# A mixture-of-experts block: the last quarter of each expert's inner columns takes both up matrices from one ring piece

## What was changed

In the last chunk (512 inner columns) the two stages `w1` and `w3` become one stage `w13`. A piece of the ring now holds two 128-row blocks of depth of both matrices (512 columns each) in place of four blocks of one; it is filled by two transfers of 512 KB, and its semaphore counts 32. The moving operand is 256 columns wide, 128 of each matrix, so that each stationary operand of that chunk is loaded once and not twice. The sums of both matrices lie in banks 0 and 1, side by side; ScalarE and VectorE read them with strides, both only after the whole stage. The turning of the chunk before stands in the middle of the stage. An expert still has 42 pieces.

```diff
--- before.py
+++ after.py
@@ -472,6 +472,10 @@
         def parts(c):
             return range(4) if c < WCHUNKS - 1 else range(2)
 
+        def joint(c):
+
+            return c == WCHUNKS - 1
+
         def half(s):
             return ring[:, s * SLOT // 2:(s + 1) * SLOT // 2]
 
@@ -479,7 +483,8 @@
 
             order = []
             for i, c in enumerate(chunks):
-                order += [("w1", c, b) for b in parts(c)] + [("w3", c, b) for b in parts(c)]
+                order += [("w13", c, b) for b in range(4)] if joint(c) else \
+                    [("w1", c, b) for b in parts(c)] + [("w3", c, b) for b in parts(c)]
                 if i:
                     order += [("w2", chunks[i - 1], b) for b in parts(chunks[i - 1])]
             return order + [("w2", chunks[-1], b) for b in parts(chunks[-1])]
@@ -502,20 +507,37 @@
         def moe_slot(u, n):
             return ((pieces_before(u) if type(u) is int else 0) + n + 4) % HALVES
 
+        def landings(kind):
+
+            return 32 if kind == "w13" else 16
+
+        def landed(order, n, s):
+
+            return sum(landings(k) for at, (k, c, b) in enumerate(order[:n + 1]) if moe_slot(0, at) == s)
+
         def slot_fills(u, n):
 
+            s = moe_slot(u, n)
             if type(u) is int:
-                return ((pieces_before(u) + n) // HALVES + 1) * 16
-            return (u - 1) * 48 + (n // HALVES + 1) * 16
+                before = [piece for _, c in PLAN[:u] for piece in stream(c)]
+                return landed(before + stream(chunks_of(u)), len(before) + n, s)
+            fixed = [piece for _, c in PLAN for piece in stream(c)]
+            each = landed(stream(WHOLE), NPIECE - 1, s)
+            return (u - 1) * each + (landed(fixed, len(fixed) - 1, s) - EXPERTS * each + landed(stream(WHOLE), n, s))
 
         def done_at(u, kind, c):
 
+            kind = "w13" if joint(c) and kind != "w2" else kind
             return pieces_before(u) + max(n for n, (k, cc, b) in enumerate(stream(chunks_of(u))) if (k, cc) == (kind, c)) + 1
 
         assert pieces_before(STATIC) == EXPERTS * NPIECE and chunks_before(STATIC) == 4 * EXPERTS
 
         def width(c):
             return WC // 4 if c < WCHUNKS - 1 else WC // 8
+
+        def both_halves(b, m):
+
+            return psum[b][:, 0:m * 2 * P].rearrange("p (g a n) -> p g a n", a=2, n=P)
 
         def groups(u):
             return GROUPS[PLAN[u][0]] if type(u) is int and u < STATIC else 4
@@ -607,17 +629,19 @@
                             sp.wait_ge(*when(*L.noted("released", held[s // 2], ("bank_full0", "-"))))
                     else:
                         sp.wait_ge(moe_used, pieces_before(u) + (n - HALVES + 1))
+                    if kind == "w13":
+                        dst = half(s).rearrange("p (k a n) -> p k a n", k=2, a=2)
+                        for a, we in enumerate((w1e, w3e)):
+                            sp.dma_start(dst[:, :, a, :], we[:, 2 * b:2 * b + 2, c * WC:c * WC + WC // 2])\
+                                .then_inc(moe_slot_full[s], 16)
+                        continue
                     if kind == "w2":
                         dst = half(s).rearrange("p (q n) -> p q n", q=2)
                         src = w2e[:, 8 * c + 2 * b:8 * c + 2 * b + 2, :]
                     else:
                         we = w1e if kind == "w1" else w3e
-                        if c < WCHUNKS - 1:
-                            dst = half(s).rearrange("p (k n) -> p k n", k=2)
-                            src = we[:, 2 * b:2 * b + 2, c * WC:(c + 1) * WC]
-                        else:
-                            dst = half(s).rearrange("p (k n) -> p k n", k=4)
-                            src = we[:, 4 * b:4 * b + 4, c * WC:c * WC + WC // 2]
+                        dst = half(s).rearrange("p (k n) -> p k n", k=2)
+                        src = we[:, 2 * b:2 * b + 2, c * WC:(c + 1) * WC]
                     sp.dma_start(dst, src).then_inc(moe_slot_full[s], 16)
 
             for s in range(2, NSLOT):
@@ -1373,6 +1397,22 @@
                                              (at + n == 512 or g == G - 1) and nk * b + k == DT - 1)
                         ins.then_inc(moe_used, 1)
 
+                def up_both(c, bs):
+
+                    n = width(c)
+                    for b in bs:
+                        w = piece("w13", c, b).rearrange("p (k a n) -> p k a n", k=2, a=2)
+                        for g in range(G):
+                            at = g * 2 * n % 512
+                            o = psum[g * 2 * n // 512][:, at:at + 2 * n].rearrange("p (a n) -> p a n", a=2)
+                            for k in range(2):
+                                for j in range(4):
+                                    ins = mm(o[GROUP * j:GROUP * (j + 1)],
+                                             hg[:, 2 * b + k, GROUP * g:GROUP * (g + 1)], w[:, k, :, j * n:(j + 1) * n],
+                                             at == 0 and b == 0 and k == 0,
+                                             (at + 2 * n == 512 or g == G - 1) and 2 * b + k == DT - 1)
+                        ins.then_inc(moe_used, 1)
+
                 def gate_up(i):
                     if i:
                         pe.wait_ge(moe_silu_ready, at0 + i)
@@ -1432,6 +1472,12 @@
                         down(i - 2)
                     if i == mid + 1:
                         turn_spread()
+                    if joint(cs[i]):
+                        pe.wait_ge(moe_silu_ready, at0 + i)
+                        up_both(cs[i], (0, 1))
+                        turn_hidden(i - 1)
+                        up_both(cs[i], (2, 3))
+                        continue
                     gate_up(i)
                     turn_hidden(i - 1)
                     lin_up(i)
@@ -1441,6 +1487,7 @@
                 turn_hidden(n - 1)
                 if type(u) is int and u + 1 < STATIC:
                     pe.wait_ge(moe_silu_ready, at0 + n)
+                    pe.wait_ge(moe_hid_ready, at0 + n)
                     gather(u + 1)
                 down(n - 1)
 
@@ -1804,6 +1851,13 @@
                     act.wait_ge(moe_used, done_at(u, "w1", cs[i]))
                     if i or not (type(u) is int and u == 0):
                         act.wait_ge(moe_turned, at0 + i)
+                    if joint(cs[i]):
+                        for b in range((G + 1) // 2):
+                            m = min(2, G - 2 * b)
+                            ins = fn(hid[:, b * 256:b * 256 + m * P].rearrange("p (g n) -> p g n", n=P),
+                                     both_halves(b, m)[:, :, 0, :], ACT.Silu)
+                        ins.then_inc(moe_silu_ready, 1)
+                        return
                     two_banks(hid, 0, G * width(cs[i]), ACT.Silu).then_inc(moe_silu_ready, 1)
 
                 def turned(i):
@@ -2573,6 +2627,13 @@
                 def multiply(i):
                     dve.wait_ge(moe_used, done_at(u, "w3", cs[i]))
                     dve.wait_ge(moe_silu_ready, at0 + (i + 1))
+                    if joint(cs[i]):
+                        for b in range((G + 1) // 2):
+                            m = min(2, G - 2 * b)
+                            x = hid[:, b * 256:b * 256 + m * P].rearrange("p (g n) -> p g n", n=P)
+                            ins = v.tensor_tensor(x, x, both_halves(b, m)[:, :, 1, :], ALU.mult)
+                        ins.then_inc(moe_hid_ready, 1)
+                        return
                     n = G * width(cs[i])
                     for at in range(0, n, 512):
                         to = min(n, at + 512)
```

## What the kernel has to compute

```python
D_MODEL = 1024; SEQ = 256; N_EXPERTS = 8; TOP_K = 2; EXPERT_FF = 3584

def expert_block(args):
    tok, e = args
    xb = h[tok]
    hid = jax.nn.silu(xb @ w_gate[e]) * (xb @ w_up[e])
    return hid @ w_down[e]
```

## Baseline

| what | value |
|---|---|
| time, median of 3 runs | 2259.38 us (2253.9 to 2260.73) |
| span of the profiled execution | 2251.6 us (its own time lies among the three runs') |
| TensorE (PE) busy | 2111.1 us, 94% |
| weight loads on TensorE (PEld) busy | 1425.1 us, 63% |
| VectorE (DVE) / ScalarE (ACT) / GpSimd (POOL) busy | 588.8 / 339.5 / 347.5 us |
| chain that ended last | PE 74%, DVE 3%, issue 2%, ACT 2%, DMA 1% |
| expert weights: transfers, size, median to landing | 336, 1024.0 KB, 8.3 us |
| instruction queues (q8, q14): packets, MB | 224 and 33, 3.67 and 0.27 |

### Profiler output for the unedited kernel

One profiled execution on the slowest core, in us unless ns is written; L12 is line 12 of the kernel. 1 busy time (PEld: TensorE's weight loads), 2 busy tenths in 40 slices (PEclk: granted clock), 3 DMA queues, 4 the chain that ended last, 5 costly groups with the idle time before them and its releaser, 6 DMA issues.

```text
span 2251.6 us, 61130 instructions
## 1 busy us (share of the span) xinstructions
PE 2111.1 (94%) x28103; PEld 1425.1 (63%) x28103; DVE 588.8 (26%) x1343; ACT 339.5 (15%) x749; POOL 347.5 (15%) x345
## 2 busy tenths in 40 slices
PE   6998889889999999998789899999999999999997
PEld 3545468548874885465588666666766667676675
DVE  2144453335430441235554500100010100001002
ACT  3104442111000000212542200000000000000001
POOL 1923355000000000193372000000000000000000
PEclk9999999999999999999799999999999999999998
DMA  9222464441322222032000699999889899989994
GB/s 321 89 84 90 153 223 139 165 149 43 107 75 75 75 94 95 0 112 75 1 3 3 245 405 375 403 406 404 304 317 384 335 388 335 386 328 409 405 323 181
DMA packets 173579, 478.75 MB, mean 213 GB/s; under 512 B 11034, under 2 KB 36490, under 8 KB 173194
## 3 DMA queue, kind: packets, MB, share of 16 engines
q1 hardware_dynamic: 170064, 473.95, 56.6%
q10 hardware_dynamic: 3258, 0.86, 0.2%
HBM read 473.74 MB, written 1.05 MB: 211 GB/s over the span
## 4 chain that ended last, share of the span: by engine, by line
PE 74%; DVE 3%; issue 2%; ACT 2%; DMA 1%; DVEq 0%; SPq 0%; ACTq 0%
PE bank L654 72%; PE bank L657 2%; DMA ring<-in_moe_w_dram 1%; ACT ring L1477 1%; ACT hT L1477 0%; DVE small L2038 0%; DVE ring L2194 0%; DVE ring L2288 0%; DVE xT L2270 0%; DVE work L1894 0%; DVE bank L2034 0%; ACT L1477 0%; DVE small L2139 0%; DVE ring L2188 0%; DVE ring L2082 0%
## 5 line engine op out<-in xcount | busy, mean ns | idle before, releaser
L654 PE MATMUL bank<-ring,hT 128*32 128x256 f32 (+2 forms) x12032 | 615.2, 353 | 11.8 <-issue 9.6
L654 PEld LDWEIGHTS bank<-ring,hT 128*32 128x32 f32 (+1 forms) x12032 | 406.8, 112 | 210.9 <-issue 23.1
L654 PE MATMUL bank<-hT,ring 128*128 128x256 f32 (+1 forms) x1392 | 435.8, 471 | 9.9 <-issue 3.5
L654 PE MATMUL bank<-ring 64*64 64x64 f32 (+5 forms) x5376 | 353.6, 259 | 33.9 <-ACT ring L1477 18.8
L654 PEld LDWEIGHTS bank<-hT,ring 128*128 128x128 f32 x1392 | 266.3, 194 | 165.6 <-issue 133.7
L654 PEld LDWEIGHTS bank<-ring 64*64 64x64 f32 (+3 forms) x5376 | 295.9, 146 | 83.9 <-issue 54.1
L654 PE MATMUL bank<-ring,gates 128*32 128x256 f32 x5152 | 289.6, 382 | 4.9 <-issue 2.4
L654 PEld LDWEIGHTS bank<-ring,gates 128*32 128x32 f32 x5152 | 177.7, 111 | 107.6 <-issue 5.3
L1477 ACT ACTIVATE gates<-bank 128x512 f32<-128x512 f32 (+3 forms) x134 | 59.8, 495 | 987.0 <-PE bank L657 584.5
L2579 DVE TENSOR_TENSOR gates<-gates,bank 128x512 f32<-128x512 f32 (+3 forms) x50 | 27.6, 581 | 612.6 <-PE bank L654 612.6
L654 PE MATMUL bank<-work,ring 128*128 128x512 f32 x352 | 151.6, 593 | 1.3 <-issue 0.7
(11 more groups left out here) (218 smaller groups left out, 1216.4 us busy)
## 6 DMA issues: line engine op xcount, KB each, us to landing
ring<-in_moe_w_dram SPq DMA_DIRECT2D x336, 1024.0 KB, 8.3
ring<-in_ada_w_dram SPq DMA_DIRECT2D x24, 2048.0 KB, 8.9
ring<-in_ffn_w_dram SPq DMA_DIRECT2D x23, 1024.0 KB, 7.9
ring<-in_w_in_dram SPq DMA_DIRECT2D x10, 2048.0 KB, 8.4
ring<-in_ffn_w_dram SPq DMA_DIRECT2D x5, 2048.0 KB, 7.7
ring<-in_w_out_dram SPq DMA_DIRECT2D x4, 2048.0 KB, 8.9
ring<-in_w_in_dram SPq DMA_DIRECT2D x2, 1024.0 KB, 16.3
table<-const_table SPq DMA_DIRECT2D x1, 1890.0 KB, 12.8
```

The lines of the kernel that those rows point to most:

```text
L654: return nc.tensor.matmul(o, w, x, start=start, stop=stop)
```

## Measured

The kernel now needs 0.54% less time.

The changed kernel takes 2243.47 us (median of 7 runs, 2237.2 to 2247.85) against 2259.38 us (7 runs, 2251.47 to 2260.73) for the kernel before: a ratio of 0.9946 with a 95% interval of 0.9928 to 0.9964, so 8 to 16 us less. The ratio compares all the runs and stands for 12 us; the two medians differ by 15.9 us. The profiled execution has a span of 2235.3 us, against 2251.6 us before.

A forecast was written before the change was run, and what follows sets the result against it. TensorE's matmul chain was taken to set the experts' time. Gaps of 10 to 12 us plus about 1 us in columns summed to 11 to 13 us less; taking 11, it predicted 2248 us, 2241 to 2257.

The forecast's parts named there:

- The stops are instructions running out: Last chunk of experts with two or three groups: TensorE gaps of 1 to 2 us, ten making 12.1 us, from instruction supply.
- Ten to twelve microseconds of stops would go: Joined stage in the experts issues at the wide chunks' rate, so nearly all 12 us of gaps go; counted 10 to 12.
- Wide matmuls save about 1 us in columns: Last chunks, 23 groups: 1472 narrow matmuls become 736 wide, saving 0.5 to 2.3 us, say 1 us.
- the top of the forecast, 3 ns each: Column saving in the last chunks: two narrow matmuls against one wide save 0.7 to 3 ns.
- Silu and product start only after the joined stage: Last chunk: their later start is covered by the down product of the chunk before, 7 us with two groups.
- The weights need not hold TensorE up: Experts: weights must come faster, but TensorE waits for them only 3.6 us in all, so the ring has slack.
- The strongest way to slower: Last chunk: halved 512 KB transfers land later, starving TensorE some 2 us per expert beyond gaps regained; about 2267 us; slower 0.07.

## Afterwards

### Why the prediction was right, and where its terms were off

In the kernel before, TensorE stood still for 0.6 to 2.2 us at a time in the last chunk of the experts with two or three groups of 32 rows, and waited for nothing that the profile shows; its rows call this "issue". The main cause of the gain is that these stops are gone: TensorE no longer runs out of instructions there. With the wide matmuls alone put back to narrow ones, and the new pieces, transfers and order kept, the stops came back and the kernel took 2258.62 us, 1.0002 of the kernel before; so the width of the matmuls carries the whole gain of 8 to 16 us.

- *The stops are instructions running out, because narrow matmuls use them up twice as fast while the DMA engines are full of weights.* Right, and shown from both sides. In the trace of the kernel before, all nine long stops of the last chunks, 14.5 us in all, end at an instruction whose number has the remainder 193 by 256, 1.3 to 1.5 us after a 16 KB packet of TensorE's instruction queue landed. A block of 256 instructions lasts 6.9 us in wide matmuls and 3.5 us in undisturbed narrow ones, while the packets that ended the stops landed 2.6 to 5.1 us after the block before had come into use. With 1.3 us more to the first instruction that is 3.9 us at the least: too late for a narrow block. In the wide chunks a packet started a median of 2.0 us after the block before came into use and took some 1.1 us; with 1.5 us more that is 4.6 us (an estimate from these rows), in time for a wide one. With the narrow matmuls kept and half of every weight transfer left out, TensorE's waits on "issue" fell from 12.1 to 0.2 us and the kernel took 2232.91 us, against 2257.75 us with whole transfers. The Trainium skill, "Runtime: NRT & Kernel Launch", section "Instruction fetch mechanics", says that an engine's instructions come in blocks of 16 KiB, 256 instructions, over a DMA queue of its own. The packets of 16,384 bytes and the remainders agree. The Trainium skill says in the same section that the cost of crossing a block is mostly hidden. In these chunks it was not, by 14.5 us.
- *Ten to twelve microseconds of stops would go.* They all went, and they were more: the row of waits from which this was read gave 12.1 us because it counts idle time only from the end of the last matmul in flight; from instruction to instruction it is 14.5 us.
- *Wide matmuls save about 1 us in columns.* The size holds, by luck in its parts: the count was wrong by two, since each matmul of the kernel stands in the trace as two MATMUL records, so 2944 narrow records became 1472 wide ones, and not 1472 became 736. At the undisturbed rates of the trace (27.8 ns narrow, 54.9 ns wide) that is 0.7 ns for each of 1472, 1.0 us; the top of the forecast, 3 ns each, came from a narrow row of 187 that ends at a stop, and whose length holds the whole of its last matmul. The experts with four groups, which had no stops, show the term by itself: their last chunk went from 29.08 to 28.92 us, 0.16 us for four groups and so some 0.9 us for 23.
- *Silu and product start only after the joined stage, but the down product of the chunk before covers them.* This held: TensorE's waits for ScalarE in the experts are the same before and after, 1.1, 0.6 and 0.4 us.
- *The weights need not hold TensorE up, since the ring has slack.* This step failed. Waits for weights rose from 3.6 to 7.0 us, and 3.6 us of them are new and stand in the second expert, with two groups. Its last chunk became longer, from 17.52 to 19.41 us, although 2.9 us of stops had gone from it; with half of every weight transfer left out the same chunk of the changed kernel took 14.68 us, so the weights cost 4.7 us there. This chunk works off a 1 MB piece in 1.93 us, and the DMA engines bring one every 2.5 to 2.7 us; they run at 404 to 408 GB/s through the first two experts, and no landed piece is left in the ring of weight pieces by then, since TensorE waits for one piece after the other. The total over all experts had hidden one expert that is bound by its weights.
- *The strongest way to slower, transfers of half the size that land later and starve TensorE by 2 us per expert, at 2267 us.* It did not come about: with one transfer of 1 MB for a joined piece the waits for weights were 6.9 us against 7.0, and the time was 2241.22 us against 2243.47. Nor does its price add up: 2 us in each of eight experts on top of 2259 us would be 2275.

So 11 us were forecast, and it became 12 us by the ratio (0.54% of 2259.38). The cause was right; that the size came out so near is in part luck, since the stops were undersized and the weights were put at nothing, and the two errors have opposite signs. In the profiled executions the seven last chunks became 13.5 us shorter: 14.5 us by the long stops, 0.8 us by the two shorter ones, some 0.9 us by columns and some 1.7 us by the lower clock in one chunk of the kernel before, less the 4.7 us that the weights took back in the second expert; 0.3 us are left over.

### What to carry to other kernels

Where a profile shows an engine idle on "issue" in the midst of short instructions, while the DMA engines are full, count its instructions and look whether the stops end at a fixed remainder by 256 just after a packet of its instruction queue landed. Here fewer and larger instructions removed such stops, and less DMA traffic at that moment nearly did. What then comes next is read stage by stage: the stage that used its weights faster than the DMA engines brought them cost 4.7 us of the gain here, however much slack the total had shown.

### What was not expected of the hardware

- Instructions were fetched later when the DMA engines were full: the packet of a block started a median of 2.0 us after the block before came into use in the wide chunks of before, up to 4.0 us in the narrow ones, and with half the weight traffic 0.3 us after it in the narrow chunks. The packets themselves took about as long in either case (medians over the run 1.07 and 1.04 us).
- After a packet's landing TensorE still stood, in each of the nine stops, for another 1.3 to 1.5 us before the next instruction ran. In the trace of the kernel before no block's first instruction ran less than 1.2 us after its packet landed.
- Which part of the late start is queueing behind weights, and which is the request itself, no run here tells apart.
